# Combination and second norm in one tile-by-tile program, one modulation group moved into it, gate products read in place

### What is the reference?

```python
mods_l = jnp.split((cond_lat @ mod_w[layer] + mod_b[layer])[:, None, :], 6, axis=-1)
mods_c = jnp.split((cond_ctx @ mod_w[layer] + mod_b[layer])[:, None, :], 6, axis=-1)
hl = modulate(rms_norm(x), mods_l[0], mods_l[1])      # h * (1 + scale) + shift
hc = modulate(rms_norm(xc), mods_c[0], mods_c[1])
...
g = jax.nn.sigmoid(glr) @ p['g2']                     # gate of the RWKV readout
...
y = moe_ffn(jnp.concatenate([hc.reshape(-1, d), hl.reshape(-1, d)], axis=0), *moe_p)
# moe_ffn ends with: y = einsum('nk,nkd->nd', gates, the rows of the two chosen experts)
xc = xc + mods_c[5] * y[:n_ctx].reshape(xc.shape)
x = x + mods_l[5] * y[n_ctx:].reshape(x.shape)
# the next layer begins with the norm above, on this x and xc
```

### What was edited?

Three things are done. The combination of the first layer and the norm of the second become one program, `combine_norm_phase`, that goes tile by tile: x stays on chip between them (it is still stored, for the second layer's residual), ScalarE weighs the first expert row, and GpSimd adds the shift rows. The combination of the second layer keeps the old program. The last modulation group moves out of routing into the new program, through a ring of two weight buffers where the others have four. In the readout, TensorE reads the gate where it lies instead of from a copy, and the first tiles' lifts and subtractions are put between those of the weights. The buffers that hold slots and gates are now allocated outside of the expert programs.

```diff
@@ -81,19 +81,20 @@
...
-FIRST_GROUPS, NORM_GROUPS, PREP_GROUPS, ROUTE_GROUPS = [(0, 0)], [(0, 1)], [(0, 2), (1, 0)], [(1, 1), (1, 2)]
+FIRST_GROUPS, NORM_GROUPS, PREP_GROUPS, ROUTE_GROUPS, COMBINE_GROUPS = [(0, 0)], [(0, 1)], [(0, 2), (1, 0)], [(1, 1)], [(1, 2)]
...
 class Mods:
...
-    def __init__(self, nc, s, d, groups, banks):
+    def __init__(self, nc, s, d, groups, banks, ring=MRING):
+        self.ring = ring
...
-        self.w = s.sb("mw", [P, MRING, MG])
+        self.w = s.sb("mw", [P, self.ring, MG])
...
-        self.w_in = [s.sem(f"mw_in{u}") for u in range(MRING)]
+        self.w_in = [s.sem(f"mw_in{u}") for u in range(self.ring)]
...
@@ -2376,7 +2377,7 @@
...
-        gs, gated_in = s.sb("gs", [P, 2, P]), s.sb("gated_in", [P, 2, BW])
+        gated_in = s.sb("gated_in", [P, 2, BW])
...
@@ -2393,7 +2394,7 @@
...
-        rg = Rounds(s.sem("pool_read"), [f"gs{u}" for u in US] + [f"bonus{u}" for u in US] + [f"{n}{u}" for n in ("b", "w") for u in US])
+        rg = Rounds(s.sem("pool_read"), [f"bonus{u}" for u in US] + [f"{n}{u}" for n in ("b", "w") for u in US])
...
@@ -2478,11 +2479,6 @@
...
-                    c0 = m * (2 * P) + (0 if m == 0 else 1)
-                    for u in US:
-                        if m:
-                            rp.wait(pool, f"g{u}", m - 1)
-                        rg.did(f"gs{u}", nc.gpsimd.tensor_copy(gs[:, u, :], gate[:, c0 + u * P:c0 + (u + 1) * P]))
...
@@ -2517,10 +2513,10 @@
 
                 def gates(q):
                     m, u = divmod(q, 2)
-                    rg.wait(pe, f"gs{u}", m)
                     if q:
                         rv.wait(pe, f"g{1 - u}", (q - 1) // 2)
-                    rp.did(f"g{u}", nc.tensor.matmul(bankG[:, :], gs[:, u, :], g2[:, :], start=True, stop=True))
+                    c0 = gap(q * P)
+                    rp.did(f"g{u}", nc.tensor.matmul(bankG[:, :], gate[:, c0:c0 + P], g2[:, :], start=True, stop=True))
 
                 def turn(m, u, b):
                     if b:
@@ -2543,11 +2539,11 @@
                     if ks[-1] == KT - 1:
                         pp.did(f"o{b}{u}", z)
 
+                gates(0)
                 pe.wait_ge(c_in, 16)
-                for u in US:
-                    turn(0, u, 0)
-                gates(0)
+                turn(0, 0, 0)
                 gates(1)
+                turn(0, 1, 0)
                 for u in US:
                     if u == 0:
                         pe.wait_ge(w_rest, len(LEAD))
@@ -2616,13 +2612,13 @@
 
                 lead_weights(range(1))
                 squares(0)
+                lift_gate(0)
                 lead_weights(range(1, 2))
                 roots(0)
+                lead(0, 0, 0)
                 lead_weights(range(2, 4))
-                for u in US:
-                    lead(0, u, 0)
-                for q in US:
-                    lift_gate(q)
+                lift_gate(1)
+                lead(0, 1, 0)
                 lead_weights(REST)
                 for u in US:
                     lead(0, u, 1)
@@ -2720,9 +2716,9 @@
                 spread_of(0)
                 rest_weights(range(1, 2))
                 normal(0)
+                rest(0, 0, (0,))
                 rest_weights(range(2, 4))
-                for u in US:
-                    rest(0, u, (0,))
+                rest(0, 1, (0,))
                 gated(0)
                 rest_weights(REST)
                 for u in US:
@@ -3041,7 +3037,7 @@
...
-        mods = None if sil is None else Mods(nc, s, d, ROUTE_GROUPS, [s.ps("macc0"), s.ps("macc1")])
+        mods = None if sil is None else Mods(nc, s, d, ROUTE_GROUPS, [s.ps("macc0")])
...
@@ -3617,6 +3613,171 @@
...
+def combine_norm_phase(nc, sems, d, yb, src, dst, slots, gates, hT, sil):
...
+    SLOTS = range(4)
+    lead, rest = hT
+    with ExitStack() as ctx:
+        s = Scope(nc, ctx, sems, "cn")
+        ident = s.sb("ident", [P, P])
+        gate, scale_row, shift_row = (s.sb(n, [P, 2, D]) for n in ("gate", "scale_row", "shift_row"))
+        idx = s.sb("idx", [P, 4, 2, 1], U32)
+        yr, x = s.sb("yr", [P, 4, 2, D]), s.sb("x", [P, 4, D])
+        first, t, h, junk = s.sb("first", [P, 2, D]), s.sb("t", [P, 2, D]), s.sb("h", [P, 2, D]), s.sb("junk", [P, D])
+        ss, sd, rstd, eps = s.sb("ss", [P, 2]), s.sb("sd", [P, 2]), s.sb("rstd", [P, 2]), s.sb("eps", [P, 1])
+        tr = [[s.ps(f"tr{u}{b}") for b in range(2)] for u in range(2)]
+        gate_in, norm_in, eps_set, scale_ready, go = (s.sem(n) for n in ("gate_in", "norm_in", "eps_set", "scale_ready", "go"))
+        y_in, x_in, x_out = ([s.sem(f"{n}{v}") for v in SLOTS] for n in ("y_in", "x_in", "x_out"))
+        indexed, weighed, joined, gated, summed, squared, rooted, united, scaled, shifted = (
+            Done(s.sem(n)) for n in ("indexed", "weighed", "joined", "gated", "summed", "squared", "rooted", "united", "scaled", "shifted"))
+        mods = Mods(nc, s, d, COMBINE_GROUPS, [s.ps("macc")], ring=2)
+        turned, lifted, rested = (Done(s.sem(n), 2) for n in ("turned", "lifted", "rested"))
+        cond = lambda q: 1 if q < CT else 0
+        at = lambda q, b: (slice(None), slice(4 * b, 4 * b + 4), slice(q * P, (q + 1) * P))
+        bank = lambda q, b: tr[q % 2][b][:, :].rearrange("p (k t) -> p k t", k=4)
+        N_NORM = 16 * 5
...
+        with nc.Block() as block:
+            @block.sync
+            def _(sp):
+                def load_x(q):
+                    if q >= 4:
+                        sp.wait_ge(x_out[q % 4], 16 * (q // 4))
+                        scaled.wait(sp, q - 4)
+                    sp.dma_start(x[:, q % 4, :], src[q * P:(q + 1) * P, :]).then_inc(x_in[q % 4], 16)
...
+                for c in range(2):
+                    sp.dma_start(gate[:, c, :], row_of(d["mods"][0, c, GATE2 * D:(GATE2 + 1) * D])).then_inc(gate_in, 16)
+                load_x(0)
+                load_x(1)
+                sp.dma_start(ident[:, :], d["ident"]).then_inc(norm_in, 16)
+                for c in range(2):
+                    sp.dma_start(scale_row[:, c, :], row_of(d["mods"][1, c, SCALE1 * D:(SCALE1 + 1) * D])).then_inc(norm_in, 16)
+                    sp.dma_start(shift_row[:, c, :], row_of(d["mods"][1, c, SHIFT1 * D:(SHIFT1 + 1) * D])).then_inc(norm_in, 16)
+                mods.load_bias(sp)
+                for q in range(NT):
+                    if q + 2 < NT:
+                        load_x(q + 2)
+                    if q < mods.n:
+                        mods.load(sp, q)
+                    summed.wait(sp, q)
+                    sp.dma_start(dst[q * P:(q + 1) * P, :], x[:, q % 4, :]).then_inc(x_out[q % 4], 16)
+                mods.store(sp)
+                mods.stored(sp)
+                for v in SLOTS:
+                    sp.wait_ge(x_out[v], 16 * ((NT + 3 - v) // 4))
...
+            @block.gpsimd
+            def _(pool):
+                def shift(q):
+                    if q == 0:
+                        pool.wait_ge(norm_in, N_NORM)
+                    scaled.wait(pool, q)
+                    shifted.did(nc.gpsimd.tensor_tensor(h[:, q % 2, :], h[:, q % 2, :], shift_row[:, cond(q), :], ALU.add))
...
+                mods.clear(pool)
+                for q in range(NT):
+                    v = q % 4
+                    if q >= 4:
+                        pool.wait_ge(y_in[v], 32 * (q // 4))
+                    indexed.did(nc.gpsimd.tensor_copy(idx[:, v, :, :], slots[:, :, q:q + 1]))
+                    indexed.wait(pool, q)
+                    if q >= 4:
+                        joined.wait(pool, q - 4)
+                    pool.sem_inc(go, 1)
+                    for k in range(2):
+                        nc.gpsimd.indirect_dma_start(yr[:, v, k, :], None, yb[:, :], bass.IndirectOffsetOnAxis(idx[:, v, k, :], 0)).then_inc(y_in[v], 16)
+                    if q >= 3:
+                        shift(q - 3)
+                for q in range(NT - 3, NT):
+                    shift(q)
...
+            @block.tensor
+            def _(pe):
+                pe.wait_ge(norm_in, N_NORM)
+                for q in range(NT):
+                    u = q % 2
+                    shifted.wait(pe, q)
+                    for b in range(2):
+                        if q >= 2:
+                            rested.wait(pe, q - 2, b)
+                        for k in range(4):
+                            n = 4 * b + k
+                            z = nc.tensor.transpose(tr[u][b][:, k * P:(k + 1) * P], h[:, u, n * P:(n + 1) * P], ident[:, :])
+                        turned.did(z)
+                    if q < mods.n:
+                        mods.product(pe, sil, q)
...
+            @block.scalar
+            def _(act):
+                def weigh(q):
+                    act.wait_ge(y_in[q % 4], 32 * (q // 4) + 32)
+                    if q >= 2:
+                        joined.wait(act, q - 2)
+                    weighed.did(nc.scalar.activation(first[:, q % 2, :], yr[:, q % 4, 0, :], ACT.Copy, scale=gates[:, 0, q:q + 1]))
...
```

(88 more changed lines are left out.)

### What does the profiler show before the change?

How to read it: one execution, slowest core, us unless ns; L and a number is a source line. 1 busy time by engine, 2 the same in 40 slices (tenths; PEclk the granted TensorE clock), 3 DMA queues, 4 the chain that set the end, 5 groups by cost and what they waited for, 6 DMA issues and landing times. The chain is left out here.

```text
span 4456.1 us, 88130 instructions
## 1 busy us (share of the span) xinstructions
PE 3731.2 (84%) x34494; PEld 2418.2 (54%) x34495; DVE 1869.8 (42%) x4520; ACT 1373.4 (31%) x3101; POOL 576.6 (13%) x898
## 2 busy tenths in 40 slices
PE   3998996698988969579999917998999795999992
PEld 1887553488888857323333306896666582333331
DVE  3322554677777666300000055424777643000004
ACT  2211664365666332011111112113666520111111
POOL 0000000034444333000000021100000010000001
PEclk6999998799999989689999957999999896999996
DMA  6221002422222234499997883214000335899984
GB/s 247 70 86 75 9 11 76 154 58 75 71 82 74 57 117 137 173 374 364 387 378 305 314 299 107 83 67 154 11 10 10 97 116 198 329 362 400 412 354 179
DMA packets 249033, 766.82 MB, mean 172 GB/s; under 512 B 76464, under 2 KB 164528, under 8 KB 217616
## 3 DMA queue, kind: packets, MB, share of 16 engines
q1 hardware_dynamic: 199184, 640.75, 38.4%
q10 hardware_dynamic: 36144, 72.89, 4.3%
q0 software_dynamic: 13392, 48.76, 2.8%
HBM read 639.54 MB, written 114.92 MB: 169 GB/s over the span
## 5 line engine op out<-in xcount | busy, mean ns | idle before, releaser
L3425 PE MATMUL ex_bY<-ex_w,ex_aT 128*64 x880 | 392.5, 599 | 51.4 <-DVE ex_aT L3490 46.2
L3425 PE MATMUL ex_bG<-ex_w,ex_xT 128*64 x880 | 391.0, 598 | 16.7 <-DMA ex_w<-in_moe_w_gate 16.7
L3425 PE MATMUL ex_bU<-ex_w,ex_xT 128*64 x880 | 390.3, 597 | 10.3 <-DMA ex_w<-in_moe_w_up 10.3
L3426 PE MATMUL ex_bY<-ex_w,ex_aT 128*64 128x512 f32 x880 | 392.8, 600 | 0.0
L3426 PE MATMUL ex_bG<-ex_w,ex_xT 128*64 128x512 f32 x880 | 391.0, 598 | 0.0
L3426 PE MATMUL ex_bU<-ex_w,ex_xT 128*64 128x512 f32 x880 | 390.3, 597 | 0.0
L3488 DVE TENSOR_TENSOR ex_a<-ex_sg,ex_bU 128x512 f32<-128x512 f32 x55 | 37.9, 689 | 772.7 <-PE ex_bU L3426 772.7
L3425 PEld LDWEIGHTS ex_bY<-ex_w,ex_aT 128*64 128x64 f32 x880 | 116.7, 138 | 280.2 <-issue 280.2
L3425 PEld LDWEIGHTS ex_bG<-ex_w,ex_xT 128*64 128x64 f32 x880 | 121.3, 138 | 266.8 <-issue 266.8
L3425 PEld LDWEIGHTS ex_bU<-ex_w,ex_xT 128*64 128x64 f32 x880 | 121.3, 138 | 260.5 <-issue 260.5
L1037 DVE TENSOR_SCALAR_CACHE_REDUCE ad_p<-ad_S 128x512 f32<-128x512 f32 (+1 forms) x384 | 215.6, 600 | 99.7 <-PE ad_S L947 99.6
(11 more groups left out here) (499 smaller groups left out, 8574.4 us busy)
## 6 DMA issues: line engine op xcount, KB each, us to landing
ex_w<-in_moe_w_gate SPq DMA_DIRECT2D x65, 2048.0 KB
ex_w<-in_moe_w_up SPq DMA_DIRECT2D x65, 2048.0 KB, 14.9
ex_w<-in_moe_w_down SPq DMA_DIRECT2D x65, 2048.0 KB
yb_dram<-ex_y ACTq DMA_DIRECT2D x55, 512.0 KB, 10.3
rm_mw<-in_mod_w SPq DMA_DIRECT2D x16, 1024.0 KB, 8.2
rt_mw<-in_mod_w SPq DMA_DIRECT2D x16, 1024.0 KB, 8.1
kb_dram<-rs_pout SPq DMA_DIRECT2D x60, 256.0 KB, 2.7
rs_KB<-kb_dram SPq DMA_DIRECT2D x120, 128.0 KB, 2.7
```

Of the source, the lines that this page charges most:

```text
L3425: nc.tensor.matmul(bank[0:BR, :], stationary[:, k, 0:BR], w[:, ds(slot + (offset + k * n), 512)], start=k == 0, stop=k == total - 1)
L3426: m = nc.tensor.matmul(bank[BR:P, :], stationary[:, k, BR:P], w[:, offset + k * n:offset + k * n + 512], start=k == 0, stop=k == total - 1)
```

### How long did it take before?

| | before |
|---|---|
| time, median of 3 | 4455.9 us (4455.9 to 4462.83) |
| the profiled execution: its own time, its span | 4457.92 us, 4456.1 us |
| TensorE busy over the span | 3731.2 us (84%) |
| VectorE, ScalarE, GpSimd busy | 1869.8, 1373.4, 576.6 us |
| moved by DMA | 766.82 MB, mean 172 GB/s |
| square of one 128x1024 tile on ScalarE in the norm, mean | 1.06 us |

### What did the forecast say?

It took three stretches to be paced by one chain while TensorE does little: readout start 3 us, routing 12, combination and norm 10. Sum 25 us less, 4431 us, between 4415 and 4446; faster 0.91.

### Did it help?

Change in run time: -0.56%.

The changed kernel takes 4435.89 us (median of 5, 4427.47 to 4436.22); beside it the kernel before took 4458.19 us (median of 5, 4455.9 to 4465.09). The ratio is 0.9944, with a 95% interval of 0.9933 to 0.9955: 0.56% faster. The profiled execution took 4435.89 us, with a span of 4434.0.

What follows compares the result with a forecast made beforehand.

Steps and rivals of the forecast that it cites:

- with one group this wait goes: 12 us: End of routing: VectorE's 11.34 us stand for the second modulation group disappears, 12 us gained.
- 3 us forecast: Start of the readout: TensorE's 9.03 us stand shrinks, four lead weights still precede the products; 3 us gained.
- let the gate copies go for nothing: Readout: the GpSimd gate copies are gone, with no gain of their own counted in the 3 us.
- 10 us forecast: Combination and norm: 112.3 us from VectorE's first work to the next stage's first transfer becomes 102.
- The loop that sets a tile's period: Combined program: scale, shift, transposes, lift, square, root, reciprocal and handovers close a loop of 8.6 us a tile.
- VectorE's own work is 6.6 us a tile and hides in it: Combined program: VectorE needs 6.6 us a tile, less than the 8.6 us loop, so it costs nothing extra.
- nine periods of a tile: Combined program: nine periods of the tile loop take 77 us.
- the first tile to its scale: Combined program: the first tile takes 7 us to its scale.
- the last tile with the group's store: End of the combined program: last tile 7 us, the modulation group's store 4 us more.
- 5 us later: Start of the combined program: it waits for more rows and begins 5 us later, an estimate.
- the 2 us that were added for the competition of the weights with the gathers: Combined program: 8 MB of weights compete with the gathers, 2 us added, 100 becoming 102.
- The slower end: Combined program: weight loads and products in series, loop 13 us, 44 us more, 4475 us; slower given 0.03.

### Why was the prediction right?

The forecast was 25 us less, 4431 us; the medians lie 22.3 us apart, at 4435.9 us. Direction and sum held, but that the sum came so close was in part luck: the readout gave 3.7 us more than forecast and the combined stage 4.8 less, and these two errors nearly cancelled.

**Main cause: a wait at the end of routing.** The step "with one group this wait goes: 12 us" held. Routing computed two modulation groups, each eight products on TensorE with 1 MB of weights. VectorE had stood 11.34 us at the end of it for the last six products of the second group, with nothing else to do, and 4.4 us of that TensorE itself stood for the weights of the last two. With this group moved out the stage went from 71.4 to 60.7 us, 10.7 of the 22.3 us. With that group alone put back into routing the stage took 71.9 us and the kernel 9.1 us more than the changed one (4445.0 against 4435.9), while the combined program ran only 2.4 us shorter. The same group cost 11.2 us where an engine waits for it at the end and 2.4 where its products pass between tiles. The measured 10.7 is 1.3 short of 12 since the work ahead of that wait took 56.7 us from the stage's first transfer instead of 55.4. With both groups in routing of the changed kernel it took 57.0, so this does not come from moving the group; the cause is open.

**Readout: 3 us forecast, 6.7 measured.** The mechanism was right for the start, where lifts and subtractions were put between the preparations of the weights: TensorE's first output product came 4.8 us sooner. The step that failed is the one that let the gate copies go for nothing: they were worth more than the new order had been priced at. TensorE works through its program in order, and once it had stood 11.16 us at a gate product for a copy of 0.7 us that GpSimd could not reach, as an operation that waited for VectorE was ahead of it. In the changed kernel it stands 6.55 us in that place, for VectorE, so some 4.6 us of the 11.16 were the copy's. With the copies alone put back the stage took 212.4 us instead of 208.3; with the old order alone put back, 211.9; with both, 216.4.

**Combination and norm: 10 us forecast, 5.2 measured.** The loop that sets a tile's period was named rightly (scale, shift, transposes, lift, square, root, scale), and its 8.6 us came out at 8.9: the shift took 0.9 us more than priced and the rest 0.6 less. But the step "VectorE's own work is 6.6 us a tile and hides in it" failed: VectorE had 8.3 us a tile and was busy for 93% of the steady part (58.25 of 62.60 us), and its sum ended only 0.2 us before the square that needs it. Its gate multiply took 3.25 us instead of 1.22 while GpSimd added the shift rows, and that add took 3.31 instead of 2.34. With the add moved to VectorE, which gives VectorE one pass more, every multiply took 1.22 to 1.23 us again, the period fell to 8.0 us, the stage to 110.6, and the kernel to 4423.4 us.

The terms of the sum were nine periods of a tile, forecast at 77 us and measured at 80.5; the first tile to its scale, 7 and 8.1; the last tile with the group's store, 11 and 10.9. The start was mis-sized too: 5 us later was forecast. VectorE's first work came 20.4 us after the stage's first transfer instead of 12.7, so 7.7, since it waited for shift and scale rows that the first tile's join, gate multiply and sum do not read. With that wait moved behind them the stage took 5.9 us less. Nothing showed the 2 us that were added for the competition of the weights with the gathers: the period was 8.9 us with the group and without it. The group cost this stage 2.4 us in all where 6 had been put down, 4 of them for its store, and it cost them behind the last scale (10.9 us to the next stage with it, 8.0 without).

**The slower end.** It had each weight load and its product in series with the transposes, 13 us a tile and 44 us more; that counts ten tiles where the sum has nine periods, so 40 would be consistent. TensorE ran the product behind a tile's transposes, while it would have waited for the next tile anyway (5.1 us and more each time for GpSimd's shift), and the period of the kernel without the group was the same. That way is shut here.

**What is left open.** From attention to the second routing the changed kernel took 2.3 us more in its profile (633.3 against 631.0), a stretch that the change does not touch. The profiles of all kernels have 627.1 to 633.6 us for it, and 686.5 to 690.5 for the experts of the first layer, so this is within the spread of single executions; what makes the spread is open. The combined program as changed took 119.7 to 121.6 us in four profiles, so its gain of 5.2 us may be as little as 3.4, and what the group costs in it may be as much as 4.2. Nor was it tried whether the wait at the end of routing would shrink with the group left there and its last weights loaded earlier.

### What carries over to other kernels?

Work with prefetched weights that nobody waits for was nearly free in a stage that is paced by a loop of other engines (2.4 us), and cost 11.2 us where its end was the end of a stage; look for such a wait at the end of each program, and move the work. Before an operation is given to GpSimd to relieve VectorE, look at what VectorE runs beside it: where that read two tensors in SBUF, the on-chip memory, the two ran one after the other here. And an engine that works in order hands on every wait ahead of an operation: TensorE stood 11.16 us for a copy of 0.7 us, 4.6 us more than it stands there without the copy.

### What did the hardware show that was not expected?

GpSimd and VectorE shut each other out, by the times of their rows, and did not merely slow each other. In a steady tile of the changed kernel (times in us from the start of the span) VectorE joins the two expert rows until 2614.25 while GpSimd's shift has started at 2613.13; it ends at 2616.44, 2.2 us behind the join, and alone it takes 2.34 (the last tile's shift, with nothing beside it, in the timeline of the changed kernel):

```profile
2675.66 2.34 POOL L3676 TENSOR_TENSOR cn_h<-cn_h,cn_shift_row 128x1024 f32<-128x1024 f32 x1 [5.62 <-DVE cn_h L3776]
```

The multiply, begun at 2614.28, ends at 2617.53, 1.1 us behind the shift, and alone takes 1.22. GpSimd's little copy of indices, begun at 2616.39, ends at 2617.57 with the multiply: 1.18 us, where it takes 0.19 at the start of the stage. Each time the later one seems to do its whole work when the earlier one is through. The Trainium skill says the same on its page "SBUF — State Buffer", in the section "SBUF: two separate sides": one pair of ports is shared by VectorE and GpSimd as "an exclusive lock, not a bandwidth split", also for a VectorE operation with two inputs in SBUF against a GpSimd operation that reads it. This case's rows agree, with 3.25 against 1.22 us and 3.31 against 2.34, and with the multiply back at 1.22 once the shift had left GpSimd. The same section says that engines and DMA do not contend in SBUF; the multiply at 1.22 us beside 332 GB/s of transfers agrees.
